# End of a first projection: the order of the last additions, weight splits and input scalings

### What does this kernel compute?

```python
def _project(x, g_pre, w_in):
    h = _rmsnorm(x, g_pre)                       # 1024 prompt tokens and 8*16 sample tokens, 2048 wide
    z = jnp.einsum('btd,de->bte', h, w_in)       # 61 column tiles of 128 here
    q, k, v, ga, qi, ki, wi, bg, cg, hc, gb = jnp.split(z, _offsets(), axis=-1)
...
def _rmsnorm(x, g):
    xf = xf * lax.rsqrt(jnp.mean(xf * xf, axis=-1, keepdims=True) + RMS_EPS)
    return (xf * g.astype(jnp.float32)).astype(x.dtype)
```

### What does the change do?

Three places change. On ScalarE, the rounding of the slices 13 to 15 moves from step i = 5 to step i = 6 of the last pair; each step begins with the split of a weight piece, so the second piece of B's first tile now comes before these roundings. On VectorE, the scaling of the same slices moves from i = 5 to i = 6, behind the addition j = 6 that opens that step. And the low parts of slices 10 to 12 move ahead of the addition j = 7.

```diff
 # ScalarE
-                    if p == NPAIR - 1 and i in (1, 2, 4, 5):
-                        for k in {1: range(5), 2: range(5, 10), 4: range(10, 13), 5: range(13, KT)}[i]:
+                    if p == NPAIR - 1 and i in (1, 2, 4, 6):
+                        for k in {1: range(5), 2: range(5, 10), 4: range(10, 13), 6: range(13, KT)}[i]:
                             xb_high(k)
...
 # VectorE
-                    if p == NPAIR - 1 and i in (3, 5):
-                        for k in {3: range(10, 13), 5: range(13, KT)}[i]:
+                    if p == NPAIR - 1 and i in (3, 6):
+                        for k in {3: range(10, 13), 6: range(13, KT)}[i]:
                             xb_scale(k)
                     if p == NPAIR - 1 and i in (1, 2):
                         for k in {1: range(5), 2: range(5, 10)}[i]:
                             xb_low(k)
+            for k in range(10, 13):
+                xb_low(k)
             combine(NPAIR - 1, 7)
-            for k in range(10, KT):
+            for k in range(13, KT):
                 xb_low(k)
             dve.wait_ge(sem_cmb, 8 * NPAIR)
             finish(NPAIR - 1)
```

### Where does the old version spend its time?

One profiled execution on the slowest core, in us unless ns is written; L12 is line 12 of the kernel. 1 busy time (PEld: TensorE's weight loads), 2 busy tenths in 40 slices (PEclk: granted clock), 3 DMA queues, 4 the chain that ended last, 5 costly groups with the idle time before them and its releaser, 6 DMA issues.

```text
span 2149.7 us, 29666 instructions
## 1 busy us (share of the span) xinstructions
PE 2100.0 (98%) x11317; PEld 1840.2 (86%) x11317; DVE 1562.3 (73%) x2343; ACT 850.8 (40%) x1223; POOL 459.6 (21%) x201
## 2 busy tenths in 40 slices
PE   5999999999999999999999999999999999999997
PEld 5899999999999988788887787788887787888886
DVE  8887778888888887889587886899896544152105
ACT  7543333333333454333454344542323444332222
POOL 0000000000000023333333332233343232333331
PEclk9999999999999999999999999999999999999999
DMA  6443332222232446444455453322334423367344
GB/s 253 159 146 113 107 129 85 85 88 93 95 105 85 159 157 144 140 144 138 123 151 180 149 167 90 123 88 99 112 101 147 155 91 113 117 206 273 126 163 158
DMA packets 169548, 287.76 MB, mean 134 GB/s; under 512 B 43584, under 2 KB 97856, under 8 KB 169280
## 3 DMA queue, kind: packets, MB, share of 16 engines
q1 hardware_dynamic: 169408, 285.86, 40.8%
HBM read 244.25 MB, written 41.56 MB: 133 GB/s over the span
## 4 chain that ended last, share of the span: by engine, by line
PE 80%; DVE 14%; issue 2%; ACT 2%; DMA 2%; POOL 0%; SPq 0%; DVEq 0%; ACTq 0%
PE ps L1297 31%; PE ps L1364 22%; PE ps L1398 17%; PE ps L1419 5%; DVE isc L2244 3%; DVE top L2243 3%; PE ps L1468 2%; PE ps L1270 2%; DVE w_lo L1924 1%; DVE act_parts L1924 1%; DVE F L2315 1%; DMA conv<-in_x_prompt 1%; PE ps L1536 1%; ACT w_hi L1572 1%; DVE conv L2119 0%
## 5 line engine op out<-in xcount | busy, mean ns | idle before, releaser
L1249 POOL TENSOR_TENSOR w_lo<-w_raw,w_hi 128x1024 fp32r<-128x1024 f32 x186 | 457.1, 2459 | 1644.5 <-ACT w_hi L1572 1644.5
L1297 PE MATMUL ps<-xop,w_hi 128*128 128x320 f32 x3424 | 758.4, 311 | 27.3 <-DVE w_lo L1924 19.0
L1364 PE MATMUL ps<-act_parts,w_hi 128*128 128x512 f32 x1952 | 618.9, 398 | 2.9 <-POOL w_lo L1249 1.8
L1572 ACT ACTIVATE w_hi<-w_raw 128x1024 fp32r<-128x1024 f32 x346 | 366.1, 1059 | 601.0 <-PE ps L1398 196.2
L1297 PEld LDWEIGHTS ps<-xop,w_hi 128*128 128x128 f32 x3424 | 575.6, 189 | 29.8 <-DVE w_lo L1924 23.5
L1297 PE MATMUL ps<-xop,w_lo 128*128 128x320 f32 x1712 | 530.7, 310 | 0.0
L1364 PEld LDWEIGHTS ps<-act_parts,w_hi 128*128 128x128 f32 x1952 | 362.3, 188 | 85.6 <-POOL w_lo L1249 3.0
L1364 PE MATMUL ps<-act_parts,w_lo 128*128 128x512 f32 x976 | 387.0, 397 | 0.0
L1398 PE MATMUL ps<-w_hi,act_parts 128*128 128x512 f32 x1024 | 337.9, 398 | 2.1 <-ACT nat L1733 1.8
L1297 PEld LDWEIGHTS ps<-xop,w_lo 128*128 128x128 f32 x1712 | 323.6, 189 | 0.0
L1398 PEld LDWEIGHTS ps<-w_hi,act_parts 128*128 128x128 f32 x1024 | 193.5, 189 | 49.4 <-ACT nat L1733 2.2
(11 more groups left out here) (201 smaller groups left out, 1959.3 us busy)
## 6 DMA issues: line engine op xcount, KB each, us to landing
w_raw<-in_w_in SPq DMA_DIRECT2D x244, 512.0 KB, 4.5
w_raw<-in_w_out SPq DMA_DIRECT2D x72, 512.0 KB, 4.9
conv<-in_x_prompt SPq DMA_DIRECT2D x17, 512.0 KB, 6.3
conv<-z_mix SPq DMA_DIRECT2D x28, 256.0 KB, 3.8
qraw<-z_qi SPq DMA_DIRECT2D x24, 256.0 KB, 4.4
x<-in_x_a SPq DMA_DIRECT2D x8, 640.0 KB, 10.3
fin_x<-in_x_prompt SPq DMA_DIRECT2D x10, 512.0 KB, 8.3
out<-o_nat SPq DMA_DIRECT2D x10, 512.0 KB, 2.7
```

Of the source, the lines that this page charges most:

```text
L1249: nc.gpsimd.tensor_tensor(w_lo[:, r], weight_source(h), w_hi[:, r].bitcast(F32), ALU.subtract).then_inc(sem_w_lo, 1)
L1297: last = nc.tensor.matmul(ps[:, bank, 0:HALF_A], wt[:, o % RING, k], xop[:, u, part, k], start=(start and k == 0 and wt is w_hi and part = ...
L1364: last = nc.tensor.matmul(ps[:, bank, 0:T_B], wt[:, r, k % 8], a[:, k], start=(k == 0 and wt is w_hi and a is act_hi), stop=(k == KT - 1 a ...
L1572: return nc.scalar.activation(out, in_, ACT.Copy)
```

### How fast was the old version?

| what | value |
|---|---|
| device time, median of 3 | 2144.69 us |
| profiled execution: its own time / span of the profile | 2151.53 us / 2149.7 us |
| busy share: TensorE matmul, VectorE, ScalarE, GpSimd | 98%, 73%, 40%, 21% |
| chain that ended last: TensorE, VectorE, issue | 80%, 14%, 2% |
| all idle of TensorE put down to GpSimd's low parts (L1249) | 1.8 us, one wait |
| granted TensorE clock, 788.0 to 799.4 us | 1.00 |
| granted TensorE clock, 799.4 to 805.0 us | 0.70 |
| granted TensorE clock, 805.0 to 811.0 us | 1.00 |

### What happened to the run time?

New time over old: 1.0014, so close to no change.

| | before | changed |
|---|---|---|
| device time, median of 22 runs each | 2146.84 us (2144.6 to 2149.32) | 2149.78 us (2147.69 to 2152.22) |
| ratio | | 1.0014, 95% interval 1.0008 to 1.002 |
| profiled execution: own time / span | 2151.53 / 2149.7 us | 2148.89 / 2147.1 us |
| TensorE idle put down to GpSimd's low parts | 1.8 us | none |
| TensorE idle before indexer scores (L1419) | 2.3 us, longest 1.0 | 6.3 us, longest 5.0 |

The changed kernel is slower by 0.14%, about 3 us. The two profiled executions stand the other way round by their spans: single executions differ by some microseconds in stretches that the change doesn't touch. So spans are not compared here. What is compared is the stretch that holds the hand-over: from the last matmul of group A (L1297) to the first matmul that puts the sample scores together (L1458).

What follows compares the result with a forecast made beforehand. TensorE was taken to bound the kernel; two waits and a lowered clock at the hand-over gave 1.12 + 1.81 + 1.64 = 4.57 us at most. With 4.3 us taken off, the forecast was 2140.4 us, range 2139.2 to 2143.0 us.

Steps and rivals of the forecast that it cites:

- The first wait: TensorE's 1.12 us wait before group B's first product, for VectorE's addition j = 6: all 1.12 us expected back.
- The second wait: TensorE's 1.81 us wait before the second half of B's first tile, for GpSimd's low part: 1.81 us expected back.
- The lowered clock: Granted clock 0.70 after the two waits, over nine matmuls: without the waits no such dip expected, 1.64 us more.
- The three terms together: Hand-over from group A to B on TensorE: 1.12 + 1.81 + 1.64 = 4.57 us back at most.
- a little may be lost: First indexer steps: waits that appear when TensorE is earlier may cost a little; 4.3 us taken off, of at most 4.57.
- The other side: VectorE passes the last pair on late, mask loads and indexer keep their old start, TensorE's gain is lost: about 2144.5 us.

### Why was the prediction wrong?

**The main cause.** The change won what it was forecast to win where the first token group hands over to the second, and lost more at the first indexer score, where TensorE now waits 4.98 us and then, at half its clock, falls another 1.9 us behind. That this wait is the loss is shown twice. With the second block's mask in columns of its own, so that VectorE doesn't wait for a mask store, the changed kernel's wait fell to 0.33 us and the ratio went from 1.0014 to 0.9983 (0.9984 on a second chip). With GpSimd's three early low parts cut to an eighth, the wait fell to 1.32 us and the ratio was 0.9983 as well. From 1.0014 to 0.9983 is 0.0031 of 2147 us, 6.7 us; the trace prices the wait and what follows it at 4.98 + 1.9 = 6.9 us.

**The first wait, forecast at 1.12 us back: right.** In the changed kernel the second group's first matmul follows the first group's last without an idle stretch.

**The second wait, 1.81 us back: right.** It stood before the second half of the second group's first tile, which needs the low part of the second weight piece. GpSimd ended that low part at 792.50 us and TensorE took it up at 796.40, with no wait.

**The lowered clock, 1.64 us back: right in this pair of traces, and not to be counted on.** The mean granted clock from 790 to 805 us was 1.00 after the change. But the kernel before with separate mask columns, in one execution, had both waits (1.11 and 1.83 us) and a granted clock of 1.00 from 797 to 803 us. The three terms together were forecast as 4.57 us; the trace shows 4.79 (16.17 us in place of 20.96 from the first group's last matmul until TensorE asks for the first score).

**That only "a little may be lost" to new waits in the first indexer steps: this step failed.** It was priced at 0.27 us (4.57 less the 4.3 taken off), without a row that says when the first score's operands are ready; the trace shows 4.98 us of wait and 1.9 us at half clock in its place. There was no slack to lose. In the kernel before, VectorE had the keys' and queries' low parts ready at 807.08 + 1.22 = 808.30 us, 16.17 us after the first group's last matmul; that is just when TensorE, 4.79 us earlier, would ask. In the changed kernel they were ready at 810.48 + 1.22 = 811.70 us, 21.05 us after it: 4.88 us late. The wait of 4.98 us is this.

**Why VectorE was late.** I took GpSimd's early operation as free for the others. Its length had been read, 6.42 us beside VectorE's low parts, but only as a price that GpSimd pays. The same trace also had VectorE paying: its last three scalings took 3.00 us beside a GpSimd operation, and the three before them, with GpSimd idle, 2.07. In the changed kernel VectorE paid: three scalings 4.78 us for 3.00, three low parts 3.73 us for 1.88, keys 1.94 for 0.69; together 1.78 + 1.85 + 1.25 = 4.88 us. With GpSimd's three operations cut the scalings took 2.06 us and the low parts 1.88 in the same order of work, so neither the new order nor the loads made them long. The Trainium skill has this in "SBUF — State Buffer", Who interferes with whom: a VectorE instruction with two SBUF inputs contends with a GpSimd instruction that reads SBUF, and whichever comes first holds the shared ports for its whole length. The traces agree: the scalings and subtractions, two SBUF inputs each, were stretched, and the additions out of PSUM, with one, were not (six of them 2.48 us with GpSimd's operation beside most of them, and 2.46 with that operation cut to an eighth). One thing in the trace of the kernel before doesn't follow from "first": GpSimd's operation is recorded from 794.75 us, yet low parts and multiplications of VectorE that began later, up to 798.94, went ahead of it at full speed (six low parts 3.69 us).

**The other side was named and priced too low.** The forecast had TensorE losing what it won, at about 2144.5 us, if VectorE passed the last pair on late and the indexer kept its old start. It didn't keep it but became later, and the wait brought a lowered clock with it: the mean granted clock was 0.50 from 810 to 815 us, and two sets of four scores with six products between them took 4.81 us (811.80 to 816.61) in place of 2.92 (813.09 to 816.01). So the sum was -4.79 + 4.98 + 1.9, about +2.1 us, which the stretch from the first group's last matmul to the first one that puts the sample scores together shows too (92.5 against 90.4 us); the timed medians say +2.94.

**Neither half is the good one.** With VectorE's new order alone the ratio was 1.0009 (0.9999 to 1.0019) and the first score waited 4.58 us, because GpSimd's operation came in beside an addition out of PSUM and the last three low parts took 5.92 us. With ScalarE's new order alone it was 1.0014 (1.0005 to 1.0022): the scalings took 5.11 us and the second group's first product, which waits for the addition behind them, waited 3.21 us in place of 1.12.

**The base was low.** The forecast subtracted from the median of three runs, 2144.69 us; over 22 runs it is 2146.84. And the trace that it was read from was one of two courses: in two further executions of the kernel before, GpSimd came in between VectorE's low parts (8.12 us for six in place of 3.69 in the first of them), the wait before the second half was gone, and the first score waited 5.45 and 4.73 us: the changed kernel's loss, without the change. The stretch to the sample scores was 95.3 and 94.6 us in place of 90.4. Yet they took 2151.84 and 2151.6 us, and the execution of the first trace 2151.53: the rest of its span was longer (2059.3 us against 2054.8 and 2055.2). So a time can't be read from this stretch alone.

**What stays open.** The size of the change's own gain. With separate mask columns in both, the changed kernel was 3.49 us faster on one chip (2145.37 and 2148.86 us). In two earlier runs, on two chips, the ratios of the same two kernels to the kernel before were 0.9983 and 0.9981, which shows no such difference. In the traces the changed one starts the first score 16.5 us after the first group's last matmul in both executions, the other 20.98 and 19.42 us after it; but over the whole stretch to the sample scores the first pair has 86.0 against 90.4 us and the second 89.9 against 89.0. That separate columns gained 0.19% without the change on one chip and nothing on another (0.9981 and 1.0002) may mean that they help the kernel before in its late course, where it waits for the mask store too (7.63 us in one execution); this was not shown. How often the kernel before takes that course, and so how much of the 2.94 us depends on it, was not measured. Why GpSimd stood back behind VectorE's operations in one execution and came in between them in another was not found.

### What carries over to other kernels?

Before placing work earlier on one engine, look at what the engines beside it do in that window and price the overlap for both: an operation that grew from 2.40 to 6.42 us in the old trace says that two engines exclude each other, not which of them will pay next time (in the same trace the other one paid, 3.00 us for 2.07). Then follow the gain to the next meeting point: subtract the gain from the time at which the critical engine asks there, and compare with when the answer is ready. Here the two differed by nothing in the trace, and a store of a mask, on nobody's list, ended the wait; giving that store its own buffer turned the same change from 1.0014 to 0.9983.

### What did the runs show of the hardware that was not expected?

The timeline of VectorE with ScalarE's new order alone, where GpSimd's operation ran from 794.23 us for 2.54 us:

```profile
794.47 2.85 DVE L1924 TENSOR_TENSOR act_parts<-conv,act_parts 128x512 fp32r<-128x512 f32 x1
797.25 1.28 DVE L1924 TENSOR_TENSOR act_parts<-conv,act_parts 128x512 fp32r<-128x512 f32 x2
```

- The hold-up here is all or nothing, and it is recorded as length, not as a wait: one low part took 2.85 us, beyond the end of GpSimd's operation (796.77 us), and the two behind it 1.28 us together, as without GpSimd beside them.
- The same program took either course, GpSimd's operation behind VectorE's six low parts and two multiplications (it ended at 801.17 us, 2.40 after 798.77, where the last of them was about done), or in between the low parts. The stretch from the first group's last matmul to the sample scores was 90.4 us in the one course and 95.3 and 94.6 us in the other.
- Behind idle stretches of 1.1 and 1.8 us before the two halves of the second group's first tile, TensorE's mean granted clock from 799.4 to 805 us was 0.70 in two traced executions and 1.00 in a third.
